# Fewer bf16 copies of the cached keys and values: eleven samples instead of sixteen, with their issue points moved

**Profile.** How to read it: one execution, slowest core, us unless ns; L and a number is a source line. 1 busy time by engine, 2 the same in 40 slices (tenths; PEclk the granted TensorE clock), 3 DMA queues, 4 the chain that set the end, 5 groups by cost and what they waited for, 6 DMA issues and landing times.

```text
span 2198.8 us, 35776 instructions; the slowest of 8 cores (2167.5 to 2198.8 us)
## 1 busy us (share of the span) xinstructions
PE 1848.6 (84%) x12738; PEld 1137.4 (52%) x12748; DVE 1042.8 (47%) x2168; ACT 608.0 (28%) x1283; POOL 344.6 (16%) x428
## 2 busy tenths in 40 slices
PE   6991735166999799878979997999999999999994
PEld 2450323034666566655646664666666666666562
DVE  6941358871223900643885435344344333333487
ACT  2120125042112511541453330230131132033244
POOL 2021335000233100112320000000000000000332
PEclk9995877587999999879989998999999999999997
DMA  9639999999777952997035444343442443534613
GB/s 166 106 46 119 122 130 112 114 111 247 129 129 130 168 96 70 313 290 123 6 53 77 67 59 67 58 79 50 86 75 51 72 74 68 87 64 87 114 63 102
DMA packets 64380, 229.67 MB, mean 104 GB/s; under 512 B 6672, under 2 KB 17808, under 8 KB 59472
## 3 DMA queue, kind: packets, MB, share of 16 engines
q0 software_dynamic: 49312, 199.20, 55.8%
q1 hardware_dynamic: 14896, 28.19, 4.3%
HBM read 377.36 MB, written 49.05 MB: 194 GB/s over the span
## 4 chain that ended last, share of the span: by engine, by line
PE 66%; DVE 12%; DMA 10%; issue 6%; another core or an unknown queue 3%; ACT 2%; DVEq 0%; POOL 0%; ACTq 0%; POOLq 0%; SPq 0%
PE psb L838 29%; PE psb L700 14%; PE psb L854 8%; PE psb L525 5%; DVE RT L1165 4%; PE psb L873 3%; DVE TS L1165 2%; DMA wbt<-w_o 2%; DMA ws<-w_glu 2%; DMA WIP<-w_in_p 1%; PE psb L719 1%; PE psb L554 1%; DVE LNT L1165 1%; DMA XPRE<-xp 1%
## 5 line engine op out<-in xcount | busy, mean ns | idle before, releaser
L838 PE MATMUL psb<-AT,ws 128*128 128x364 bf16 (+1 forms) x4128 | 645.4, 318 | 2.0 <-DVE UE L1567 2.0
L838 PEld LDWEIGHTS psb<-AT,ws 128*128 128x128 bf16 x4128 | 402.7, 98 | 244.3 <-issue 3.8
L854 PE MATMUL psb<-ACTG,ws 128*128 128x364 bf16 (+1 forms) x1344 | 218.4, 323 | 19.3 <-DVE RT L1165 10.7
L1165 DVE TENSOR_TENSOR RT<-RT,psb 128x364 f32<-128x364 f32 (+1 forms) x288 | 140.9, 527 | 192.0 <-PE psb L854 121.0
L854 PEld LDWEIGHTS psb<-ACTG,ws 128*128 128x128 bf16 x1344 | 132.6, 99 | 104.5 <-issue 27.6
L700 PE MATMUL psb<-AT,ws 128*128 128x364 bf16 (+1 forms) x1056 | 170.5, 324 | 9.6 <-DMA ws<-w_o 8.7
L1567 DVE CAST UE<-psb 128x364 bf16<-128x364 f32 x88 | 43.1, 531 | 249.6 <-PE psb L838 249.6
L1547 DVE SCALAR_TENSOR_TENSOR CA<-GE,CW,CA 128x128 f32<-128x128 f32 (+3 forms) x264 | 135.9, 570 | 52.9 <-ACT CA L1143 48.0
L1635 POOL TENSOR_TENSOR LNT<-LNT,RT 128x364 f32<-128x364 f32 (+2 forms) x98 | 123.2, 1257 | 187.9 <-DVE RT L1165 147.3
L700 PEld LDWEIGHTS psb<-AT,ws 128*128 128x128 bf16 x1056 | 104.6, 99 | 75.0 <-issue 15.1
L1165 DVE TENSOR_TENSOR RT<-RT,LNT 128x364 f32<-128x364 f32 (+2 forms) x224 | 142.7, 705 | 0.7
(11 more groups left out here) (255 smaller groups left out, 2442.1 us busy)
## 6 DMA issues: line engine op xcount, KB each, us to landing
ws<-w_gate POOLq DMA_DIRECT2D x22, 1024.0 KB, 9.5
ws<-w_up POOLq DMA_DIRECT2D x22, 1024.0 KB, 9.5
kTb<-kTs POOLq DMA_DIRECT2D x16, 1024.0 KB, 46.9
vb<-vs POOLq DMA_DIRECT2D x16, 1024.0 KB, 46.5
ws<-w_down POOLq DMA_DIRECT2D x32, 512.0 KB, 6.5
ws<-kTb POOLq DMA_DIRECT2D x10, 1024.0 KB, 13.7
ws<-vb POOLq DMA_DIRECT2D x10, 1024.0 KB, 11.5
RT<-xr SPq DMA_DIRECT2D x4, 2180.0 KB, 31.3
```

The lines of the kernel that those rows point to most:

```text
L838: ins = pe.matmul(out=bank(t)[:, 0:c1 - c0], lhsT=W[:, kc, (f % 2) * 128:(f % 2) * 128 + 128], rhs=AT[:, kc, c0:c1], start=(kc == 0), stop ...
L854: ins = pe.matmul(out=bank(t)[:, 0:c1 - c0], lhsT=W[:, fl, (mo % 2) * 128:(mo % 2) * 128 + 128], rhs=ACTG[gi % 2][:, fl, c0:c1], start=(fl ...
L1165: tt = lambda out, a, b, op: dve.tensor_tensor(out=out, in0=a, in1=b, op=op)
```

**Old kernel.**

| what | value |
|---|---|
| median of 3 runs | 2194.87 us (2188.8 to 2210.02) |
| profiled execution, its own time | 2200.62 us |
| its span on the slowest core (6) | 2198.8 us (cores: 2167.5 to 2198.8) |
| TensorE matmuls busy | 1848.6 us, 84% |
| VectorE, ScalarE, GpSimd busy | 47%, 28%, 16% |
| HBM read, written | 377.36 MB, 49.05 MB |
| chain that ended last | PE 66%, DVE 12%, DMA 10%, issue 6% |
| copies kTs to kTb, x16 | 46.9 us from issue to landing (median) |
| copies vs to vb, x16 | 46.5 us from issue to landing (median) |

**Computes.**

```python
u = x @ w_in
a_out, new_pool = pool_mixer(u[..., :D_POOL], pool_buf, pos0, w_pool, pool_scale)
b_out, new_re, new_im = ssm_mixer(u[..., D_POOL:], h0_re, h0_im, ...)
mix = jnp.concatenate([a_out, b_out], axis=-1) @ w_out
h = layer_norm(ALPHA * x + mix, ln1_g, ln1_b)
h = layer_norm(ALPHA * h + cross_attn(h, mk, mv, w_q, w_o), ln2_g, ln2_b)
f, new_conv = conv_ffn(h, conv_buf, w_gate, w_up, conv_w, conv_b, w_down)
y = layer_norm(ALPHA * h + f, ln3_g, ln3_b)

def cross_attn(h, k, v, w_q, w_o):
    q = (h @ w_q).reshape(nb, t, N_XHEADS, XHEAD_DIM)
    s = jnp.einsum('bthd,bmhd->bhtm', q, k).astype(jnp.float32) * (XHEAD_DIM ** -0.5)
    p = jax.nn.softmax(s, axis=-1).astype(v.dtype)
    o = jnp.einsum('bhtm,bmhd->bthd', p, v).reshape(nb, t, N_XHEADS * XHEAD_DIM)
    return o @ w_o
```

**Modification.** Samples 0 to 4 are no longer copied: their keys and values are loaded from the f32 inputs directly into the slots. The copies of samples 5 to 15 (22) are issued as four behind u's tokens, three among the pooling chunks, seven beside the first pass of the scan and eight behind it. In attention the wait for the copies stands ahead of sample 5 instead of sample 0.

```diff
-    kTb = nc.dram_tensor("kTb", [16, 128, KC, NMEM], BF16, kind="Internal").ap()
-    vb = nc.dram_tensor("vb", [16, 128, 2, D], BF16, kind="Internal").ap()
+    KVF = 5
+    kTb = nc.dram_tensor("kTb", [16 - KVF, 128, KC, NMEM], BF16, kind="Internal").ap()
+    vb = nc.dram_tensor("vb", [16 - KVF, 128, 2, D], BF16, kind="Internal").ap()
...
-                pool.dma_start(out=out[k // 2], in_=src[k // 2], max_dma_last_dim=8192).then_inc(*sig.dma("kv_cast", k))
+                pool.dma_start(out=out[k // 2], in_=src[KVF + k // 2], max_dma_last_dim=8192).then_inc(*sig.dma("kv_cast", k))
...
-        kv_cast(6)
+        kv_cast(4)
...
         for m in range(8):
             if 2 < m + 2 < 8:
                 load(("ip", m + 2), w_in_p[m + 2])
-            kv_cast(1)
+            if m in (1, 3, 5):
+                kv_cast(1)
...
-            if g2 % 4 == 2:
-                kv_cast(1)
             if g2 == 6:
...
                 pool.dma_start(out=WPL, in_=w_pool.rearrange("b p k n -> p b k n")).then_inc(*sig.dma("wpl", 0))
-        kv_cast(10)
+            if g2 >= 6 and g2 % 4 == 2:
+                kv_cast(1)
+        kv_cast(8)
+        assert kv_done[0] == 2 * (16 - KVF)
...
-        pool.wait_ge(*sig.total("kv_cast"))
         for q in range(16):
-            load(("sk", q), kTb[q])
-            load(("sv", q), vb[q])
+            if q == KVF:
+                pool.wait_ge(*sig.total("kv_cast"))
+            load(("sk", q), kTs[q] if q < KVF else kTb[q - KVF])
+            load(("sv", q), vs[q] if q < KVF else vb[q - KVF])
```

**Effect.** The kernel now needs 1.5% less time.

The changed kernel takes 2161.49 us (median) against 2191.88 us for the kernel before, measured together. The ratio is 0.9845, with a 95% interval of 0.9802 to 0.9889: faster by about 1.5%. One of the four runs of the changed kernel took 2398.29 us, with a lower clock on four of its cores, and the ratios here leave such slow runs out. The profiled execution took 2163.68 us, with a span of 2161.0 us on its slowest core (7); over all eight cores the mean span fell from 2183.1 to 2149.4 us.

A forecast was written before the change was run, and what follows sets the result against it. The prediction took the kernel to be bound by DMA where the change acts, with weight loads queued behind copies. Its sum was 2195 - 39 (chunks) - 13 (w_glu) + 22 (attention) = 2165 us, range 2140 to 2190.

The forecast's parts named there:

- Chunks: Pooling chunks: two copies fewer ahead of chunk 2's weights save 19 us, later w_in_p waits about 20; 39 us together.
- States: Load of the scan's states: its 20.32 us on the chain were left as they are, with no gain counted.
- w_glu: Load of w_glu: copies end before its issue, so about 13 us of its two waits, 15.9 us together, go.
- Attention: Attention's loads: seven of ten direct f32 loads cost 3.1 us more each, 22 us that land on the end.
- strongest counter-case: Chunks, held by VectorE and GpSimd, give back only 19 us; ten f32 loads cost 63 us; 2239 us in all.

**Why the prediction was right, and where it was off.**

The prediction was 2165 us in a range of 2140 to 2190; the kernel took 2161.49 us. Its sum had three terms, for the pooling chunks, w_glu and attention, and a fourth, for the states, was missing. The main cause of the gain is that the pooling chunks no longer wait for their weights behind copies in the same queue. GpSimd reaches the issue of w_glu 48.2 us sooner (mean of eight cores), against 21.1 us that attention costs more.

**Chunks, foreseen 39 us, measured 39 to 40.** The claim was that two copies less ahead of chunk 2's weights save 19 us and that the later waits for w_in_p give some 20 us. On the slowest cores the longest wait fell from 48.60 to 29.06 us, and the eighth chunk was done at 265.7 instead of 305.8 us, 40.1 us sooner; by the mean of the eight cores it was 39.0 us (265.8 instead of 304.8). The wait ahead of the first matmul of chunk 2, before and after:

```profile
218.09 0.59 PE L554 MATMUL psb<-XOWN,WIP 128*128 128x512 bf16 x1 [48.60 <-DMA WIP<-w_in_p]
```
```profile
196.56 0.58 PE L555 MATMUL psb<-XOWN,WIP 128*128 128x512 bf16 x1 [29.06 <-DMA WIP<-w_in_p]
```

With these two copies put back ahead of chunk 2's weights, the eighth chunk was done 19.7 us later (285.5 us, mean), w_glu's issue came 19.1 us later and the end 20.8 us. With eight copies instead of three among the chunks as well (still 22 in all), the eighth chunk was done another 19.1 us later (304.6 us, mean). So each half of the term is shown by a run. On the slowest cores the earlier start of chunk 2 (196.56 instead of 218.09 us) covers 21.5 us, and the other 18.6 us come between there and the eighth chunk, where the DMA share after is 0.55 for 40 us: one copy to two chunks is less than the chunks' own work, as the prediction argued.

**States, foreseen 0, measured 9 us.** This was the step that failed: the 20.32 us on the chain for the load of the scan's states (H from h) were left as they were, without a reason. The load is issued when the eighth chunk is done, and after the change the seven copies issued so far had all landed by then: the window of 255 to 265 us shows a DMA share of 0.26.

```profile
255.00:265.00 10.00, 0.10 (x2) 0.00 (x0) 9.90 (x20) 1.38 (x3) 2.34 (x3) 0.50 0.26 104
```

SyncE's issue and the VectorE operation that needs the data, before:

```profile
305.80 0.34 SPq L1833 DMA_DIRECT2D H<-h  x1
```
```profile
326.22 0.69 DVE L1165 TENSOR_TENSOR TQ<-PWre,H 128x512 f32<-128x512 f32 x1 [14.93 <-DMA H<-h]
```

And after:

```profile
265.71 0.34 SPq L1837 DMA_DIRECT2D H<-h  x1
```
```profile
271.45 1.02 DVE L1166 TENSOR_TENSOR TQ<-PWre,H 128x512 f32<-128x512 f32 x1
272.39 4.68 DVE L1166 TENSOR_TENSOR TQ<-PWim,H 128x512 f32<-128x512 f32 x1
```

The load landed 4.0 us after its issue instead of 20.3 (on the eight cores 3.6 to 5.6 instead of 17.7 to 20.3), and VectorE, which had waited 14.93 us, did not wait. From the eighth chunk's end to this operation it takes 5.7 instead of 20.4 us. Part is lost again at once: the next operation takes 4.68 instead of 0.68 us, while GpSimd computes D4 beside it. At the issue of w_glu 48.8 - 40.1 = 8.7 us are left of it on the slowest cores, and 48.2 - 39.0 = 9.2 us by the means. The other kernels bear this out: from the issue of the load to that of w_glu it takes 168.3 and 168.9 us (means) in the two kernels where the load is slow, before and with 22 copies at the old points, and 158.5 to 159.2 us in the four where it takes under 5 us on the mean.

The Trainium skill, DMA: Bandwidth & Descriptors, section "Issuing engines are not separate DMA queues", says that transfers interleave on the same 16 DMA engines whichever engine started them. The trace agrees in that SyncE's transfers were slow beside GpSimd's copies. But the load of the states did not have SyncE's queue for itself before: the store of the pooling history, issued at 297.73 us, 8.1 us ahead of it, on that queue, was still under way. These are the sizes and the times to landing (the last number, us), before and after:

```profile
s_pool<-PH SPq DMA_DIRECT2D x1, 960.0 KB, 15.8
H<-h SPq DMA_DIRECT2D x1, 512.0 KB, 20.3
```
```profile
s_pool<-PH SPq DMA_DIRECT2D x1, 960.0 KB, 3.9
H<-h SPq DMA_DIRECT2D x1, 512.0 KB, 4.0
```

After, the store was issued at 256.22 us and had landed before the load was issued. How the 16 us divide between sharing with the copies and the slowed store ahead is not shown; both go back to the copies under way.

**w_glu, foreseen 13 us, measured 6.5.** That w_glu would no longer queue behind copies held: they end at 422 us, 3 us before its issue, instead of at 498 us, 24 us behind it, and its blocks land within 16.7 us instead of 62.2. The term, which took 13 of the slowest core's 15.9 us of waiting as gain, was mis-sized on two counts. It was read from the slowest core alone, while two of the eight cores had not waited for w_glu at all and the mean wait was 8.5 us. And not all of a removed wait is gained: on the slowest cores, too, this stretch shrank by only 9.6 us (347.3 to 337.7). Ahead of w_glu's first matmul lies the work on z, the matmul's other operand. From the issue of w_glu to that matmul it takes 31.8 to 33.8 us on the eight cores after, and took 33.0 and 32.5 us on the two that had not waited before.

Removing copies is what makes the shift last. With the same new issue points but all 32 copies, the kernel reached w_glu's issue 47.5 us sooner and then stood for 95.75 us waiting for it: 2233.46 us, slower than before by 1.9%. With only 22 copies at the old points it reached w_glu as late as before and took 0.8% more time. Alone, each half loses (mean spans +39.6 and +14.3 us); together they gain 33.7 us.

**Attention, foreseen +22 us, measured +21.1.** The estimate was that seven of the ten f32 loads fall into the stretch where DMA is full, at about 3.1 us more each. On the slowest core three were issued by 807 us and seven from 821.7 us on, and the DMA share from 820 to 880 us was 0.95. With bf16 loads in their place the stretch took 157.1 instead of 178.4 us. Behind attention nothing was given back or lost: 1212.5 and 1212.4 us from there to the end.

So the strongest counter-case, that the chunks would give back only 19 us and each f32 load would cost as much as a copy for 2239 us, did not come about on either count. By the means of the eight cores the terms are -48.2, -6.5, +21.1 and -0.1 us, against -39, -13 and +22 in the prediction: two misses of opposite sign, 9 us too little for the states and 6.5 us too much for w_glu, nearly cancel. That the total came within 4 us of the forecast is luck in this part.

**What to carry to other kernels.**

Before counting what a background copy costs, list what is issued behind it on the same queue and when that is needed: here each of two copies ahead of a weight block cost TensorE 9.4 us, while those behind the last urgent load landed before w_glu was issued and made TensorE wait for nothing. List the other queues as well: the store and the load on SyncE's queue were slowed by the copies on GpSimd's. In these runs moving background transfers later paid only where the queue was empty again when the next urgent load was issued; otherwise the wait came back whole, and larger where another queue joined. Transfers can be left out where their place in time is dear (copies among chunks) and paid for where they are used, if the direct load costs less than what it replaces; read a wait on all cores before it enters the sum.

**What the runs showed of the hardware.**

The three kinds of transfer have one common measure. With the DMA full (shares of 0.97 to 1.02), bf16 loads moved 318 to 333 GB/s, f32 loads cast to bf16 164 GB/s, and copies within DRAM 108 to 109 GB/s, all counted in bytes written. Counted in HBM bytes read and written, that is 318 to 333, 328 and 3 x 109 = 327 GB/s. By these rates a copy with its later load costs 9.6 + 3.3 = 12.9 us of full DMA and the direct f32 load 6.4 us (an estimate). No run here tells whether HBM or the DMA engines set this limit. The Trainium skill, DMA: Bandwidth & Descriptors, section "Where 436 GB/s comes from", puts the HBM side at about 358 GB/s per core; the highest window shown here, 333 GB/s, is 7% below that.

Here a transfer on a second queue did not wait for the backlog of the first, and it delayed it. In the run with all 32 copies at the new points, the residual xr went from SyncE in the middle of the copies. Its first quarter landed 18.7 us after its issue, though copies issued 130 us earlier were still waiting. From 460 to 500 us SyncE's queue moved 7.29 MB and the copies' queue 1.87 MB, 47 GB/s instead of 109, and the last copy landed at 549 us, 33 us later than the 516 us worked out from the copies alone. The Trainium skill, DMA: Bandwidth & Descriptors, section "Queues, rings and completion order", says that each DMA engine goes round-robin between the queues it has work for. The trace agrees in that both queues moved data in the same 40 us; in what portions they took turns is not shown.
